# Experts' loop with its empty iterations first

**Profile.** One profiled execution on the slowest core, in us unless ns is written; L12 is line 12 of the kernel. 1 busy time (PEld: TensorE's weight loads), 2 busy tenths in 40 slices (PEclk: granted clock), 3 DMA queues, 4 the chain that ended last, 5 costly groups with the idle time before them and its releaser, 6 DMA issues. The chain is left out here.

```text
span 2242.0 us, 37208 instructions
## 1 busy us (share of the span) xinstructions
PE 1997.1 (89%) x10882; PEld 1668.8 (74%) x10883; DVE 1307.2 (58%) x2302; ACT 1082.4 (48%) x1842; POOL 596.5 (27%) x668
## 2 busy tenths in 40 slices
PE   6989999997799999838988947999999999999995
PEld 4777777775699898736877735877888888788884
DVE  4464553644355555437677656887455687764662
ACT  3543445343577677632222216766444566654551
POOL 2151513405000000012223332443222332432221
PEclk9999999999899999778999968999999999999998
DMA  5244343413444444444555317998886799997682
GB/s 168 79 140 157 104 150 103 149 57 109 159 137 138 138 137 150 139 141 147 194 180 161 113 38 264 371 372 306 257 267 203 240 333 346 323 320 228 222 273 47
DMA packets 202434, 423.70 MB, mean 189 GB/s; under 512 B 16147, under 2 KB 68371, under 8 KB 202364
## 3 DMA queue, kind: packets, MB, share of 16 engines
q1 hardware_dynamic: 181292, 357.56, 46.1%
q0 software_dynamic: 21072, 65.26, 11.0%
HBM read 349.96 MB, written 72.81 MB: 189 GB/s over the span
## 5 line engine op out<-in xcount | busy, mean ns | idle before, releaser
L938 ACT ACTIVATE b_p<-b_sc,b_ow 128x256 f32<-128x256 f32 (+1 forms) x384 | 172.4, 450 | 109.8 <-DVE b_ow L990 103.9
L535 DVE TENSOR_TENSOR a_w_lo<-a_w_raw,a_w_hi 128x512 fp32r<-128x512 f32 x160 | 129.8, 860 | 144.9 <-ACT a_w_hi L423 143.8
L2065 DVE TENSOR_TENSOR e_d_lo<-routing_raw,e_d_hi 128x2048 fp32r<-128x2048 f32 x64 | 145.0, 2292 | 54.6 <-ACT e_d_hi L1995 54.2
L2139 PE MATMUL e_g_ps<-e_g_hi,e_x_lo 128*128 128x512 f32 x376 | 149.5, 398 | 25.3 <-DVE e_x_lo L2070 18.5
L2065 DVE TENSOR_TENSOR e_g_lo<-routing_raw,e_g_hi 128x2048 fp32r<-128x2048 f32 x64 | 144.7, 2288 | 40.2 <-ACT e_g_hi L1995 39.1
L678 PE MATMUL a_mm_ps<-a_w_hi,a_hn_lo 128*128 128x512 f32 x384 | 155.6, 405 | 12.5 <-DVE a_w_lo L535 12.5
L2065 DVE TENSOR_TENSOR e_u_lo<-routing_raw,e_u_hi 128x2048 fp32r<-128x2048 f32 x64 | 144.7, 2286 | 17.8 <-ACT e_u_hi L1995 17.3
L2139 PE MATMUL e_y_ps<-e_d_hi,e_m_lo 128*128 128x512 f32 x376 | 151.3, 402 | 3.9 <-issue 2.5
L2139 PE MATMUL e_u_ps<-e_u_hi,e_x_lo 128*128 128x512 f32 x376 | 151.3, 402 | 1.6 <-DVE e_u_lo L2065 1.5
L1050 PE MATMUL b_o_ps<-b_v_in,b_pt 128*128 128x64 f32 x1200 | 151.3, 279 | 0.1
L680 PE MATMUL a_mm_ps<-a_w_hi,a_hn_hi 128*128 128x512 f32 x384 | 150.7, 392 | 0.0
(11 more groups left out here) (282 smaller groups left out, 4732.8 us busy)
## 6 DMA issues: line engine op xcount, KB each, us to landing
routing_raw<-expert_w_gate SPq DMA_DIRECT2D x64, 1024.0 KB, 10.6
routing_raw<-expert_w_up SPq DMA_DIRECT2D x64, 1024.0 KB, 8.9
routing_raw<-expert_w_down SPq DMA_DIRECT2D x64, 1024.0 KB, 9.2
a_w_raw<-w_in SPq DMA_DIRECT2D x40, 1024.0 KB, 5.5
b_qk_in<-qkv SPq DMA_DIRECT2D x48, 512.0 KB, 4.5
attn_o<-b_ow POOLq DMA_DIRECT2D x48, 264.0 KB, 4.5
c_ob<-attn_o SPq DMA_DIRECT2D x16, 792.0 KB, 4.9
qkv<-a_z SPq DMA_DIRECT2D x24, 512.0 KB, 4.9
```

The lines of the kernel that those rows point to most:

```text
L535: dve.tensor_tensor(w_lo[:, j, piece(q), :], w_raw[:, j, piece(q), :], w_hi[:, j, piece(q), :].bitcast(F32), ALU.subtract).then_inc(wlo_do ...
L938: act.activation(p[:, k % 4, x, w:], sc[:, k % 2, x, w:], ACT.Exp, scale=-1.0, bias=ow[:, j, D_ATTN + h:D_ATTN + h + 1], accum_out=ow[:, j ...
L2065: dve.tensor_tensor(lo[:, c, :], raw[:, c, :], hi[:, c, :].bitcast(F32), ALU.subtract).then_inc(done, 1)
L2139: pe.matmul(out, s_lo[:, k, :], w_hi(k), start=(k == 0), stop=False)
```

**Timings so far.**

- time, median of 3 (lowest to highest): 2242.08 us (2235.78 to 2247.44)
- profiled execution: 2243.52 us, span 2242.0 us
- busy: PE 89%, PEld 74%, DVE 58%, ACT 48%, POOL 27%
- HBM traffic: read 349.96 MB, written 72.81 MB
- mean granted clock of TensorE: 0.947
- experts' stage: from about 1341 us to the end

**Computes.**

```python
# mixture of experts: top-1 group, then top-2 experts of it; 2048 tokens x 2 = 4096 assignments
order = jnp.argsort(expert)
counts = jnp.zeros((N_EXPERTS,), jnp.int32).at[expert].add(1)
padded = (counts + MOE_BLOCK - 1) // MOE_BLOCK * MOE_BLOCK      # blocks of 128 rows, each of one expert
...
def run_block(args):
    xb, e = args
    return (jax.nn.silu(xb @ w_gate[e]) * (xb @ w_up[e])) @ w_down[e]
...
contrib = (out_rows[dest].astype(jnp.float32) * gate[order][:, None]).astype(h.dtype)
return jnp.zeros((m, d), h.dtype).at[tok_sorted].add(contrib).reshape(b, s, d)
```

**Modification.** The loops keep their number of iterations. Before, iteration `b` worked on block `b` if `b < nb`, so the iterations for blocks that do not exist were the last ones. Now iteration `i` works on block `i + nb - MAX_BLOCKS`, shifted by the loop's first block, and does nothing while that lies below the first: the empty iterations are the first ones, on each of the five engines. The block's number is made by `late`, in registers, once in each full iteration; the branch's condition has one more addition.

```diff
--- before.py
+++ after.py
@@ -1903,6 +1903,12 @@
 
             return read(engine, B_EXP, b, 0, EXPERTS - 1) + 1
 
+        def late(engine, i, nb, first):
+
+            block = engine.alloc_register()
+            engine.reg_alu(block, engine.to_reg(i + nb - MAX_BLOCKS), first, ALU.max)
+            return engine.snap(block, min_val=first, max_val=MAX_BLOCKS - 1)
+
         def count(engine):
             return read(engine, B_COUNT, 0, 0, MAX_BLOCKS - MIN_BLOCKS) + MIN_BLOCKS
 
@@ -1924,8 +1930,9 @@
             down = ((d_raw, w_down, d_in, dlo_done),)
             load_if_new(1, gate_up)
             nb = count(sync)
-            with sync.Fori(1, MAX_BLOCKS) as b:
-                with sync.If(b < nb):
+            with sync.Fori(1, MAX_BLOCKS) as i:
+                with sync.If(i + nb > MAX_BLOCKS + 0):
+                    b = late(sync, i, nb, 1)
                     load_if_new(b + 1, gate_up)
                     load_if_new(b, down)
 
@@ -1974,8 +1981,9 @@
                 gather(b)
                 load_ids(b + 1)
             store(0)
-            with pool.Fori(2, MAX_BLOCKS) as b:
-                with pool.If(b < nb):
+            with pool.Fori(2, MAX_BLOCKS) as i:
+                with pool.If(i + nb > MAX_BLOCKS + 1):
+                    b = late(pool, i, nb, 2)
                     gather(b + 2)
                     load_ids(b + 3)
                     store(b - 1)
@@ -2045,8 +2053,9 @@
             y_half(0)
             new(1, *d)
             body(2)
-            with act.Fori(3, MAX_BLOCKS) as b:
-                with act.If(b < nb):
+            with act.Fori(3, MAX_BLOCKS) as i:
+                with act.If(i + nb > MAX_BLOCKS + 2):
+                    b = late(act, i, nb, 3)
                     y_half(b - 2)
                     new(b - 1, *d)
                     body(b)
@@ -2115,8 +2124,9 @@
             y_half(0)
             new(1, *d)
             body(2)
-            with dve.Fori(3, MAX_BLOCKS) as b:
-                with dve.If(b < nb):
+            with dve.Fori(3, MAX_BLOCKS) as i:
+                with dve.If(i + nb > MAX_BLOCKS + 2):
+                    b = late(dve, i, nb, 3)
                     y_half(b - 2)
                     new(b - 1, *d)
                     body(b)
@@ -2185,8 +2195,9 @@
                 down(b - 1, begun(pe, b - 1))
 
             body(1)
-            with pe.Fori(2, MAX_BLOCKS) as b:
-                with pe.If(b < nb):
+            with pe.Fori(2, MAX_BLOCKS) as i:
+                with pe.If(i + nb > MAX_BLOCKS + 1):
+                    b = late(pe, i, nb, 2)
                     body(b)
             m_transposes(nb - 1)
             down(nb - 1, begun(pe, nb - 1))
```

**Effect.** Change in run time: +0.52%.

| | before | after |
|---|---|---|
| time, median of 20 each (lowest to highest) | 2237.93 us (2226.66 to 2247.44) | 2249.06 us (2239.18 to 2255.73) |
| ratio to before | | 1.0052, 95% interval 1.0038 to 1.0065 |
| profiled execution, span | 2243.52 us, 2242.0 us | 2250.32 us, 2248.8 us |
| mean granted clock of TensorE | 0.947 | 0.948 |

The change makes the kernel slower by 0.52%, some 11 or 12 us. In the two traces the experts' stage is 9.1 us longer from its first `e_x_hi` to the end (893.0 and 902.2 us: 2242.0 less 1348.97, 2248.8 less 1346.63); the stages ahead of it, which the change does not touch, were 2.3 us shorter in the second trace.

A forecast was written before the change was run, and what follows sets the result against it. TensorE was taken to set the experts' stage's pace, the weight stream pressing too where every block brings a new expert. Minus 10 (end), plus 13 (front), plus 1 (register work): 4 us slower, 2246 us, range 2237 to 2257.

The forecast's parts named there:

- Which iterations are empty, and how many: Experts' stage loops: 47 blocks, from 376 matmuls per weight at 8 each, leave 16 of 61 to 63 iterations empty per engine.
- TensorE's stall at the front: After TensorE's second block: 8.2 us of empty turns, about 0.8 for the added addition, 2 of clock, plus 11 us.
- The stall of VectorE comes one block later and is paid for separately: VectorE, 11.5 to 12.5 us behind TensorE's delay; third block's down weight, low half, about 7 us late, clock 2 us.
- SyncE and GpSimd hide their turns: On SyncE and GpSimd the empty turns at the front hide in long waits; no time added.
- What is got back (the step that failed): TensorE, 20 us late, regains at most 7 us of DMA waiting, as the stream loses 12 or 13; front costs 13.
- The saving at the end: Between last full block and closing work: TensorE's 8.2 us standstill and some 2 us of half clock go, 10 us saved.
- Register work in full iterations: In the 45 full iterations the new register work hides behind queued matmuls: 0 to 2 us, 1 in the sum.
- The strongest other way: At the front, queued weight loads continue through the stalls: cost only 4 or 5 us, kernel 2236 us; no separate chance given.

The follow-up runs named there:

- the cheaper turns one block earlier: Changed kernel with ScalarE's and VectorE's 16 empty turns made one block earlier, under a branch condition that can never hold; ratio to the kernel before 1.0013.
- the full turns there: Changed kernel with ScalarE's and VectorE's 16 empty turns made one block earlier, under a condition the compiler must keep; ratio to the kernel before 0.9985.

**Why the prediction was right in direction and short by half of the loss or more.**

The main cause: the 16 empty iterations of each engine stood at the end, where all engines make them together; at the front they fall at two places, and TensorE, which sets the pace, pays for both. It stands still for 10.2 us after its second block; VectorE and ScalarE make their empty turns one block later, which makes TensorE wait 7.4 us more; and the weight stream, whose buffers are freed only as the other engines go on, stops behind each of the two. Counted from the stage's start, the last full iteration was 17.85 us late in the trace, and 8.71 us were saved at the end: 9.1 us slower, by the timed ratio 1.0052 about 11.6 us. With the empty iterations taken out the kernel took 0.9965 of the time before. With those of VectorE and ScalarE moved beside TensorE's, at about full cost, it took 0.9985 (0.9960 to 1.0010), and the 7.4 us wait was gone.

The forecast of the time, 2246 us, is closer to the measured 2249.06 than the forecast of the change, 4 us, is to the 9 or 12 measured, and that is luck: the sum started from 2242.08 us, the median of three times, where the median of twenty is 2237.93. The forecast that the change would stay within 0.5%, held at 0.78, just missed: 0.52%, with an interval (0.38 to 0.65) that holds 0.5.

Point by point:

- **Which iterations are empty, and how many.** The prediction counted 16 from 376 matmuls per weight. Right: the number is 63 less 47, and the cut to 47 turns removed the whole lateness. The loops have 60 to 62 iterations, not the 61 to 63 it gave; nothing hangs on that.
- **TensorE's stall at the front.** Forecast 8.2 us, 0.8 for the added addition and 2 of half clock, 11 in all. Measured 10.21 us, and with the half clock behind it a lateness of 12.4 at the next block; with TensorE's loop alone turned round (its empty turns first, those of the other engines still last) it was 12.7. The forecast was somewhat too small.
- **The stall of VectorE comes one block later and is paid for separately.** Forecast: 11.5 to 12.5 us of VectorE, and the low half of a down weight about 7 us too late. Measured 10.55 and 7.40 us. The 7 came out well in part by chance: 11.5 to 12.5 less the 3 us that the half had to spare make 8.5 to 9.5. The order of things was right: with all loops but TensorE's turned round the same wait of 7.41 us stood alone, and that kernel took 1.0034 of the time.
- **SyncE and GpSimd hide their turns.** Right for SyncE: the first load behind its empty turns was issued 0.2 us early. TensorE waited nowhere for rows that GpSimd gathers.
- **What is got back (the step that failed).** The prediction let TensorE recover the 7 us in which it had waited for the weight stream (between 1460 and 1600 us, where the DMA share was 1.05 in the first 40 us and 0.89 in the rest, so not full throughout), and put the stream's own loss at 12 or 13 us, so 13 us for the front. The stream lost more, since both stalls hold it up: the first made the loads 12.4 us late, and the down load behind VectorE's empty turns came 22.3 us late in the stage (1441.57 against 1421.65 us, and the stage began 2.3 us earlier). The DMA share fell to 0.52 and 0.59 in two windows of 20 us that had 1.05 and 1.04. TensorE went from 21.0 us late at the sixth block to 18.5 at the thirteenth and 17.85 at the last, 3.2 us got back. The front cost 17.85 us where 13, with 1 for the register work, was forecast. The other kernels agree: the most that a weight load was late was 22.3, 12.7, 9.7, 12.2 and 12.2 us in the five kernels with empty turns at the front (all loops, TensorE's alone, all but TensorE's, and the two with VectorE's and ScalarE's turns beside TensorE's), TensorE at the end 17.85, 9.56, 5.75, 8.10 and 6.35, so 3 to 6 us less each time, and in none did it get back 7. No run loosened the stream, with a second buffer for instance, so this link is read from traces and not tried.
- **The saving at the end.** Forecast 10 us, 2 of them from the clock. Measured 8.71: TensorE still paused 2.15 us ahead of its last product, and eight matmuls behind it took 0.43 us. In the kernel without empty turns the pause was as long, the clock stayed full, and 10.09 us were saved. So the clock's share of the saving is there in some runs only.
- **Register work in full iterations.** Forecast 0 to 2 us, 1 in the sum. Measured none: blocks follow in 17.72 us before and after, and the kernel that has this work and no empty turns is not late anywhere.
- **The strongest other way.** It was that queued weight loads carry the stream through the stalls, so that the front costs 4 or 5 us and the kernel takes 2236. They did not carry it through even one: with TensorE's loop alone turned round, the next load came 12.7 us late and the DMA share fell to 0.53 in the 20 us behind the stall. TensorE's lateness then fell from 12.7 to 8.3 us within three blocks, but at the last one it was 9.6.

One place bears on the size of a turn. The Trainium skill, in "Advanced Engine Details and Errata", section "Control Flow Timing", puts a compare-and-branch at about 108 ns and an unconditional one at about 51 ns. The traces show more where a branch is taken: on VectorE the next instruction starts 0.27 to 0.29 us after such a branch began, two of them lie in each empty turn, and a turn is 0.70 us. Where it is not taken, at the first full iteration, the next starts after 0.09 us. The measurement decides.

That the stalls come from fetching code is another way to read them: the Trainium skill says in "Runtime: NRT & Kernel Launch", section "Instruction fetch mechanics", that a taken branch to code outside the engine's window has to fetch it by DMA first. The traces show no such thing for the empty turns: the two queues that carry instructions moved 38 and 32 packets before, 38 and 32 after, and 38 and 32 with the empty turns taken out (38 and 33 with TensorE's loop alone turned round).

Left open: why TensorE's standstill is 8.21 us at the end and 10.21 at the front, with as many turns. The front has one more addition in each turn, which on VectorE made a turn 0.76 us in place of 0.70; no run has the longer condition at the end, so place and condition are not parted. Open too is how much of the difference between the trace's 9.1 us and the timed 11.6 us (interval 8.5 to 14.5) is chance.

**What to carry to other kernels.**

Idle loop turns that every engine must make cost least, as far as these runs show, where all engines make them at the same time, or where queued work or a wait covers them. Loops that are peeled to different depths on different engines make empty turns at the front at different blocks, and the engine that sets the pace pays for each group. A stall near the front of a stream with single buffers also stops the loads behind it, so little of it is got back later; count the recovery by the loads' lateness, not by the idle time that the busy engine had before. The better remedy is to make no empty turns: loops cut to 47 turns took 0.9965 (0.9947 to 0.9984) of the time before, the best order of empty ones 0.9985 (0.9960 to 1.0010), and the two intervals overlap. How to let the data set the number of turns, and what that costs, was not tried.

**What the runs showed of the hardware.**

**The cost of a turn in registers and branches.** In the kernel with TensorE's loop alone turned round, VectorE's empty turns lie on the chain that ended last. One turn of it, start, length and what:

```profile
2215.36 0.04 DVEq L2124
2215.40 0.03 issue
2215.43 0.06 DVEq L2124
2215.48 0.23 issue
2215.71 0.04 DVEq L2124
2215.75 0.03 issue
2215.78 0.06 DVEq L2125
2215.85 0.21 issue
```

0.70 us, of which 0.44 are the two stretches behind a branch: what follows a taken branch starts 0.21 to 0.23 us after its end, more than the register instructions take. In the kernel after, VectorE's turns at the front lie on the chain too. The last empty one and the first full one, at the line of the `If`:

```profile
1433.96 0.06 DVEq L2128
1434.01 0.21 issue
...
1434.71 0.05 DVEq L2128
1434.76 0.04 issue
```

Where the branch is not taken only 0.04 us follow it. From one `If` to the next it is 0.76 us here, with the added addition. The chain has 16 empty turns, from 1422.08 to 1434.58 us: 12.5 us. VectorE's standstill, 10.55 us, is shorter, since its first turns ran while the subtraction before them was still going on (it ended at 1424.68 us). So a standstill divided by the number of turns is not the cost of a turn.

**The clock after a short pause.** Timelines of TensorE at the end of the kernel after, and of the one without empty turns. The pause is the same; matmuls behind it last 0.63 us in the one and 0.39 in the other, and start 0.43 and 0.23 us apart.

```profile
2228.57 0.47 PE L2149 MATMUL e_y_ps<-e_d_hi,e_m_lo 128*128 128x512 f32 x1 [2.15 <-DVE e_m_lo L2090]
...
2230.08 0.63 PE L2151 MATMUL e_y_ps<-e_d_hi,e_m_hi 128*128 128x512 f32 x1
```

```profile
2209.55 0.47 PE L2150 MATMUL e_y_ps<-e_d_hi,e_m_lo 128*128 128x512 f32 x1 [2.15 <-DVE e_m_lo L2091]
...
2210.32 0.39 PE L2150 MATMUL e_y_ps<-e_d_hi,e_m_lo 128*128 128x512 f32 x1
```

Two more traces have this pause of 2.15 us: with the cheaper turns one block earlier half clock followed it, with the full turns there it did not. So the clock stayed at 2.4 GHz in two traces of four and fell to 1.2 in the other two, and a saving that rests on it is not to be counted on.
